# Attention of a diffusion step: weights, weighted keys and values split in two parts, with three part products in place of one product

## The chip, the core and the metric

The kernel runs on one core of a Trainium2 chip. The metric is the device time of one execution in microseconds (us), taken as the median of several. Within the core TensorE (PE in the profile) multiplies matrices and writes to the accumulation memory `ps` of eight banks, VectorE (DVE) and ScalarE (ACT) work element by element, GpSimd (POOL) and SyncE (SP) here mostly start transfers. The engines run side by side and wait for each other by semaphores. Each takes its own instructions in the order in which they are written.

## The reference, cut to what matters

The program computes one layer of a two-mixer backbone for 128 context tokens and 1024 latent tokens: norms, a large input projection (`w_in`), a bidirectional mLSTM ("attention" here), a pooling mixer, gates, an output projection and a gated feed-forward part. All is float32. The change touches the mLSTM, which for each head and direction goes over the tokens in pieces and carries a state `C`:

```python
kv_chunk = jnp.einsum('bhcsk,bhcsv->bhckv', kc * ew[..., None], vc)
...
C_new = a[..., None, None] * C + g[..., None, None] * kv_c
...
wts = jnp.exp(D - m_t[..., None])
qk = jnp.einsum('bhctk,bhcsk->bhcts', qc, kc) * wts
num = jnp.einsum('bhcts,bhcsv->bhctv', qk, vc) + sc[..., None] * jnp.einsum('bhctk,bhckv->bhctv', qc, Cs)
den = jnp.sum(qk, axis=-1) + sc * jnp.einsum('bhctk,bhck->bhct', qc, ns)
```

There are 4 heads, keys have 128 columns and values 256. The kernel uses pieces of 128 tokens, nine of them. A column of ones is put behind the values, so that the same product also gives `den` and the normaliser state: 257 columns.

## The kernel before

**Units and steps.** The input projection is cut into 45 units of 128 output columns (list `mains` of `plan`), each a matrix product over all 1152 tokens in three blocks `b`. From unit `SEG` (the tenth) on, each unit is paired with one attention step. Step `e = 9h + i` is head `h`, piece `i`; unit and step together are called a segment here and named (h, i). A step works on two pieces, one of each direction (`d`), except that i = 0 is the context piece for both directions. So PE has a unit of long products, and at its end the products of the step.

**The two kinds of product.** The products of the projection take float32 operands that have been split: a high part, rounded to the format F32R, and a low part, the rest. One product is then three part products, hi by hi, hi by lo, lo by hi (L1095 to L1097; L1278 to L1280 for value units, whose blocks have 256 columns; L1210 to L1212 with 272 columns). The products of the attention take plain float32; PE does each as two instructions of the trace.

**The step on PE.** `attention_values` (L1246) waits for `att_weights` of its step, then issues for each direction: weights by values, L1262 (`Pt` by `vaug`, 257 columns); for i > 0 scaled queries by state, L1264 (`qs` by `Cst`), added in the same bank; for i < 8 weighted keys by values, L1266 (`k_weighted` by `vaug`), which becomes the new state. After the step come, for i < 5, the score products of the next step (L1243, L1244), then four very small products of the adaptive modulation (L1118), then the next unit.

**The step on DVE.** In the same segment DVE first does the modulation products `ada_products` (L2392, L2396), splits the weights of a later unit (L2175, where a helper makes every low part), adds to the gates of step e + 1 (L2317), and makes the operands of step e in `attention_weights` (L2319): `Pt` (L2334, L2337), `qs` (L2340), `k_weighted` (L2345). The last of them gives `att_weights`. Then `attention_outputs` waits for PE's products and updates the state (L2360) and the outputs (L2364 to L2377).

**The step on ACT.** ACT rounds the high parts of the weights of a later unit (`hi_split`, L1595), copies each finished block of the unit out of the banks (L652 for `qT`, `kT` and `stage`, L1839 for `vaug`), takes the exponential of the gates of step e + 1 (`exps`, L1811), and for i in 1 to 4 caches the scores (L1852). In the segment after a head it also sums squares (L1771).

**What sets the order.** The order of the units is that of `plan`. During head h the units of head h + 1 are computed: values v, v, then queries q, then keys k, then five others (gates and the like). `kT` and `qT` have two buffers each, for even and odd heads. The gates of a step come by transfer into one of `GSLOTS` = 4 slots of `GE`: SP issues them in `gates_load` behind the weight load of a unit and waits before them until the state of the step `GSLOTS` earlier is done. Later loads in SP's queue stand behind that wait.

Of the kernel before, what the change touches and what calls it, by code (L numbers as in the profile page):

```python
# [27 lines left out]
P = 128  # L28
# [10 lines left out]
DK = 128  # L39
DV = 256  # L40
VW = DV + 1
DFF = 2816
NF = DFF // P
NC = NF // 2
# [45 lines left out]
def plan():  # L90

    rest = [("o", j) for j in range(8)] + [("ga", j) for j in range(8)] + [("gb", j) for j in range(8)]
    mains = [("gates", 0), ("q", 0), ("v", 0), ("v", 1)] + [("u", g) for g in range(4)]
    mains += [("k", 0)]
    seg_start = len(mains)
    for h in range(NH):
        seg = []
        if h + 1 < NH:
            seg += [("v", 2 * h + 2), ("v", 2 * h + 3), ("q", h + 1), ("k", h + 1)]
            seg += rest[:5]  # L100
            rest = rest[5:]
        else:
            seg += rest
        mains += seg
    return mains, seg_start


def build(nc, x_prompt, x_sample, state_C, state_n, state_m, c, c_ctx, w_ada, b_ada, g_pre_mix, g_post_mix,
# [7 lines left out]
    NORM_AT[NM - 1] = NH - 1  # L116
    RS = 3
    LS = 5
    GSLOTS = 4
    SEEN = (NT - 1) // 2  # L120
    HALF = SEEN + 1
    KV_BANK = (7, 4)
# [88 lines left out]
    def values_q(h):  # L211

        return unit_done_q(mains.index(("v", 2 * h + 1)))
# [4 lines left out]
    def place(name, shape, dt=F32, at=None):  # L218
        size = int(np.prod(shape[1:])) * (2 if dt == BF16 else 4)
        off = base[0] if at is None else at  # L220
        if at is None:
            base[0] += (size + 31) // 32 * 32
        return nc.alloc_sbuf_tensor_at(name, shape, dt, offset=off)
# [20 lines left out]
    for i in range(2):  # L244
        base_of_head1 = base[0]
        qT[i] = place(f"qT{i}", [P, T])
        kT[i] = place(f"kT{i}", [P, T])
        vaug[i] = place(f"vaug{i}", [P, NT, VW])
        if i == 0:
            SC0 = base[0]  # L250
            work = [place(f"work{j}", [P, T]) for j in range(2)]
        HM1 = base[0]
        hm[i] = place(f"hm{i}", [P, NT, DV])
    stage = [place(f"stage{i}", [P, T]) for i in range(2)]
    base_of_gates = base[0]
    GE = place("GE", [P, GSLOTS, 2, 2, P])
    a_tok = place("a_tok", [P, NT, 2, NH])
    en_tok = place("en_tok", [P, NT, 2, NH])
    ST0 = base[0]
# [1 line left out]
    Cctx = place("Cctx", [P, 2, VW])  # L261
    AT0 = base[0]
    Pt = place("Pt", [P, 2, P])
    k_weighted = place("k_weighted", [P, 2, P])
    qs = place("qs", [P, 2, P])
    SC = place("SC", [P, SEEN, 4, P])
    ada_part = place("ada_part", [P, 2, P])
# [187 lines left out]

    down_in, f_in = [S(f"down_in{n}") for n in range(DR)], [S(f"f_in{n}") for n in range(DR)]
    down_hi_done, down_ready, down_used = S("down_hi_done"), S("down_ready"), S("down_used")
    final_means, final_roots, final_done = S("final_means"), S("final_roots"), S("final_done")
    x1_in = [S(f"x1_in{i}") for i in range(3)]
    last_done = S("last_done")  # L460
    y_stored, y_last = S("y_stored"), S("y_last")
# [178 lines left out]
    def step_tiles(i):  # L640

        return (0, 0) if i == 0 else (i, NT - i)
# [47 lines left out]
    with nc.Block() as block:  # L690
# [396 lines left out]
        def _(pe):  # L1087
# [159 lines left out]
            def attention_values(h, i, d):  # L1247
                e = h * 9 + i
                cx = 0 if i == 0 else (i, NT - i)[d]
                v = h % 2  # L1250

                pe.wait_ge(att_weights, e + 1)
                if i == 0 and d == 0:

                    pe.wait_ge(evac0, values_q(h))
                if i == 1 and d == 0:
                    pe.wait_ge(state_in, 64 * (h + 1))

                if e and d == 0:
                    pe.wait_ge(att_outputs, 2 * e)  # L1260
                    pe.wait_ge(att_state, 2 * e)
                pe.matmul(ps[:, 5 + d, 0:VW], Pt[:, d, :], vaug[v][:, cx, :], start=True, stop=(i == 0))  # L1262
                if i:
                    mm = pe.matmul(ps[:, 5 + d, 0:VW], qs[:, d, :], Cst[:, d, :], start=False, stop=True)  # L1264
                if i < NT - 1:
                    mm = pe.matmul(ps[:, KV_BANK[d], 0:VW], k_weighted[:, d, :], vaug[v][:, cx, :], start=True, stop=True)  # L1266
                mm.then_inc(att_values, 1)

            def value_product(m, half, b):
# [307 lines left out]
        def _(act):  # L1577
# [8 lines left out]
            def hi_split(s):  # L1586

                if s >= S_FF:
                    return ff_hi(s - S_FF)
                n = raw_n(s)  # L1590
                w = unit_width(s)

                act.wait_ge(landed[n % RS], 16 * (n // RS + 1))
                free_slot(act, s)
                act.activation(split_of(s)[0][:, 0:w], raw[:, n % RS, 0:w], ACT.Copy).then_inc(hi_ready, 1)  # L1595
# [161 lines left out]
            def sig(what, d):  # L1757
                w = load_of[(what, d)]
                act.wait_ge(tile_in[w % LS], 16 * (w // LS + 1))
                act.activation(tiles[:, w % LS, :], tiles[:, w % LS, :], ACT.Sigmoid).then_inc(sigmoids_done, 1)  # L1760

            def hm_norm(h):

                act.wait_ge(att_outputs, 18 * (h + 1))
                for t in range(NT):
                    if t:

                        act.wait_ge(head_squares, NT * h + t)

                    out = ps[:, 7, 0:DV] if h == NH - 1 else SC[:, SEEN - 1, 0:2, :].rearrange("p a b -> p (a b)")  # L1770
                    act.activation(out, hm[h % 2][:, t, :], ACT.Square,  # L1771
                                   accum_out=hstat[:, 0, t:t + 1]).then_inc(head_squares, 1)
# [6 lines left out]
            for m, (kind, idx) in enumerate(mains):  # L1779
# [8 lines left out]
                    act.activation(work[j][:, :], work[j][:, :], ACT.Sigmoid).then_inc(o_sigmoid, 1)  # L1788
                if not (kind == "v" and idx % 2):
                    hi_split(m + 2)  # L1790
                q0 = 3 * use_of[("main", m)]
                if m in ADA_AT:
                    j = ADA_AT[m]
# [371 lines left out]
        def _(dve):  # L2165
# [155 lines left out]
            def attention_weights(h, i):  # L2321
                e = h * NT + i
                v, bank = h % 2, 3
                W, E = GE[:, e % GSLOTS, :, 0, :], GE[:, e % GSLOTS, :, 1, :]

                dve.wait_ge(att_exps, e + 1)
                if i < HALF:
                    dve.wait_ge(att_scores, HALF * h + i + 1)
                    part = lambda n: ps[:, bank, n * P:(n + 1) * P]
                else:  # L2330
                    dve.wait_ge(att_cached, SEEN * (h + 1))
                    part = lambda n: SC[:, NT - 1 - i, n, :]
                if 1 <= i < HALF:
                    dve.tensor_tensor(Pt[:, :, :], ps[:, bank, 0:2 * P].rearrange("p (a b) -> p a b", b=P), W, ALU.mult)  # L2334
                else:
                    for d in range(2):
                        dve.tensor_tensor(Pt[:, d, :], part(0 if i == 0 else 1 - d), W[:, d, :], ALU.mult)  # L2337
                if i:
                    for d, cx in enumerate(step_tiles(i)):
                        ins = dve.tensor_tensor(qs[:, d, :], qT[v][:, cx * P:(cx + 1) * P], E[:, d, :], ALU.mult)  # L2340
                for d in range(2 if i < NT - 1 else 0):
                    last = (1 - d) * (P - 1)
                    n = 2 if i == 0 else 2 + d if i < HALF else 3 - d

                    ins = dve.tensor_scalar(k_weighted[:, d, :], part(n), W[:, d, last:last + 1], None, ALU.mult)  # L2345
                ins.then_inc(att_weights, 1)

            def attention_outputs(h, i, d):
# [536 lines left out]
```

## Time and profile before

| what | value |
|---|---|
| time before, median of 3 runs | 1744.5 us (1742.88 to 1747.29) |
| the profiled execution, its own time | 1743.16 us |
| its span in the trace | 1741.3 us |
| PE busy | 1728.4 us, 99% of the span |
| DVE busy | 1197.4 us, 69% |
| ACT busy | 681.6 us, 39% |
| granted clock of PE | 0.999 of full speed |
| attention steps | from about 177 us to 734 us of the span |

The span is what the trace covers; 1.9 us of the profiled execution lie around it. In a row of the timeline the first number is the start in the span and the second the time until the instruction's end. Matmuls overlap, so their duration is longer than their share of PE: what one costs is the distance from its start to the start of the next.

### The profile page before, as it was taken

To read this page: it belongs to the slowest core of one execution; us is meant where nothing else is said; L and a number is where in the kernel's file an instruction comes from. 1 tells how busy PE (TensorE), PEld (TensorE's weight loads), DVE (VectorE), ACT (ScalarE), POOL (GpSimd) and SP (SyncE) were. 2 spreads that over 40 slices of the span, in tenths; PEclk is the share of its full clock that TensorE was granted. 3 is DMA by queue.
4 is the path that set the end of the run, shared out by engine and by line. 5 is a ranking of instruction groups with operands and counts; after the bars stand their busy time and mean duration, and the time that the engine had idled before them with its cause. 6 is when DMAs were issued, how large, how long until landed. Compare 5 with 4: busy or idle time off the path is not lost.

```text
span 1741.3 us, 26886 instructions
## 1 busy us (share of the span) xinstructions
PE 1728.4 (99%) x10432; PEld 1624.4 (93%) x10432; DVE 1197.4 (69%) x2550; ACT 681.6 (39%) x1231; POOL 256.3 (15%) x255
## 2 busy tenths in 40 slices
PE   9999999999999999999999999999999999999998
PEld 3999999999999999999988899999999999888887
DVE  4776655565566566364464579888888888788898
ACT  4543222333144243362243454433434444444354
POOL 1010000100100000010000061343433333100000
PEclk9999999999999999999999999999999999999999
DMA  9215234425434464265232331333322222686876
GB/s 347 64 44 165 68 118 125 126 75 158 105 107 141 138 151 166 91 235 157 98 123 95 121 102 66 97 103 117 94 68 72 70 74 76 208 277 222 266 251 243
DMA packets 216275, 236.17 MB, mean 136 GB/s; under 512 B 11568, under 2 KB 160828, under 8 KB 216148
## 3 DMA queue, kind: packets, MB, share of 16 engines
q1 hardware_dynamic: 200916, 179.54, 33.9%
q0 software_dynamic: 10752, 38.00, 6.5%
q10 hardware_dynamic: 4480, 16.91, 2.4%
q8 instruction: 83, 1.36, 0.3%
q14 instruction: 44, 0.36, 0.1%
HBM read 181.49 MB, written 52.92 MB: 135 GB/s over the span
## 4 chain that ended last, share of the span: by engine, by line
PE 89%; DVE 6%; DMA 2%; ACT 1%; issue 1%; SPq 1%; POOL 1%; DVEq 0%; POOLq 0%; ACTq 0%
PE ps L1455 18%; PE ps L1095 13%; PE ps L1096 13%; PE ps L1097 13%; PE ps L1397 6%; PE ps L1472 4%; PE ps L1473 4%; PE ps L1474 4%; PE ps L1262 2%; PE ps L1266 2%; PE ps L1264 2%; PE ps L1278 2%; PE ps L1280 1%; PE ps L1279 1%; DVE mid_g L2652 1%; DVE up_lo L2175 1%
## 5 line engine op out<-in xcount | busy, mean ns | idle before, releaser
L1095 PE MATMUL ps<-H_hi,ring_hi 128*128 128x384 f32 x1200 | 406.0, 338 | 0.4
L1096 PE MATMUL ps<-H_lo,ring_hi 128*128 128x384 f32 x1200 | 401.2, 334 | 0.0
L1097 PE MATMUL ps<-H_hi,ring_lo 128*128 128x384 f32 x1200 | 401.1, 334 | 0.0
L1095 PEld LDWEIGHTS ps<-H_hi,ring_hi 128*128 128x128 f32 x1200 | 225.4, 188 | 1.9 <-DVE H_lo L2175 1.6
L1096 PEld LDWEIGHTS ps<-H_lo,ring_hi 128*128 128x128 f32 x1200 | 225.5, 188 | 0.3
L1097 PEld LDWEIGHTS ps<-H_hi,ring_lo 128*128 128x128 f32 x1200 | 225.3, 188 | 0.0
L2360 DVE SCALAR_TENSOR_TENSOR Cst<-Cst,GE,ps 128x257 f32<-128x257 f32 x56 | 26.8, 478 | 163.4 <-PE ps L1266 163.4
L1455 PE MATMUL ps<-T_hi,up_hi 128*128 128x288 f32 x608 | 130.6, 296 | 0.7 <-ACT held_g L2010 0.7
L1455 PE MATMUL ps<-T_hi,up_lo 128*128 128x288 f32 x608 | 130.2, 296 | 0.0
L1455 PE MATMUL ps<-T_lo,up_hi 128*128 128x288 f32 x608 | 130.1, 296 | 0.0
L2175 DVE TENSOR_TENSOR up_lo<-up_raw,up_hi 128x512 fp32r<-128x512 f32 x114 | 89.6, 789 | 57.2 <-ACT up_hi L1968 57.2
L1472 PE MATMUL ps<-B_hi,A_hi 128*128 128x512 f32 x308 | 120.1, 390 | 0.4 <-DVE A_lo L2175 0.4
L2396 DVE SCALAR_TENSOR_TENSOR ada_part<-raw,condT,ada_part 128x128 f32<-128x128 f32 x448 | 120.3, 345 | 0.0
L1473 PE MATMUL ps<-B_lo,A_hi 128*128 128x512 f32 x308 | 119.9, 389 | 0.0
L1474 PE MATMUL ps<-B_hi,A_lo 128*128 128x512 f32 x308 | 119.8, 389 | 0.0
L1455 PEld LDWEIGHTS ps<-T_hi,up_hi 128*128 128x128 f32 x608 | 97.8, 189 | 1.7 <-ACT held_g L2010 1.2
L1455 PEld LDWEIGHTS ps<-T_hi,up_lo 128*128 128x128 f32 x608 | 97.9, 189 | 0.0
L1455 PEld LDWEIGHTS ps<-T_lo,up_hi 128*128 128x128 f32 x608 | 97.9, 189 | 0.0
L1455 PE MATMUL ps<-H_hi,up_lo 128*128 128x288 f32 x456 | 97.8, 296 | 0.0
L1455 PE MATMUL ps<-H_hi,up_hi 128*128 128x288 f32 x456 | 97.8, 296 | 0.0
L1455 PE MATMUL ps<-H_lo,up_hi 128*128 128x288 f32 x456 | 97.5, 295 | 0.0
L1968 ACT ACTIVATE up_hi<-up_raw 128x512 fp32r<-128x512 f32 x114 | 68.7, 620 | 69.8 <-POOL up_raw L1052 68.3
(331 smaller groups left out, 3596.7 us busy)
## 6 DMA issues: line engine op xcount, KB each, us to landing
raw<-in_w_in_dram SPq DMA_DIRECT2D x44, 512.0 KB, 4.2
up_raw<-in_w_up_dram SPq DMA_DIRECT2D x38, 512.0 KB, 5.1
w_raw<-in_w_down_dram SPq DMA_DIRECT2D x66, 256.0 KB, 3.3
raw<-in_w_ada_dram SPq DMA_DIRECT2D x32, 512.0 KB, 5.4
X<-z_f SPq DMA_DIRECT2D x44, 256.0 KB, 3.8
GE<-z_gates SPq DMA_DIRECT2D x72, 128.0 KB, 4.1
w_sub<-in_w_down_dram SPq DMA_DIRECT2D x33, 256.0 KB, 3.6
z_w_diff<-w_raw SPq DMA_DIRECT2D x22, 256.0 KB, 2.4
```

What stands on the lines that cost most here:

```text
L1095: pe.matmul(out, whi, xhi, start=first, stop=False)
L1096: pe.matmul(out, whi, xlo, start=False, stop=False)
L1097: return pe.matmul(out, wlo, xhi, start=False, stop=last)
L1262: pe.matmul(ps[:, 5 + d, 0:VW], Pt[:, d, :], vaug[v][:, cx, :], start=True, stop=(i == 0))
L1397: mm = pe.matmul(ps[:, bank + hb, :], x[:, k, tok], w[:, hb * 512:(hb + 1) * 512], start=(n == 0 and first), stop=(n == KD - 1 and last))
L1455: mm = pe.matmul(ps[:, bank + sb, 0:SB], wt[:, w], x[:, k0 + k, cols], start=(k == 0 and n == 0), stop=(k == KD // 2 - 1 and n == 2))
L1472: pe.matmul(out, xhi, whi, start=first, stop=False)
L1473: pe.matmul(out, xhi, wlo, start=False, stop=False)
L1474: return pe.matmul(out, xlo, whi, start=False, stop=last)
L1968: act.activation(up_hi[i][:, :], src, ACT.Copy).then_inc(up_hi_done, 1)
L2175: return dve.tensor_tensor(out, full, hi.bitcast(F32), ALU.subtract)
L2396: ins = dve.scalar_tensor_tensor(out=part, in0=w, scalar=condT[:, cond, k:k + 1], in1=part, op0=ALU.mult, op1=ALU.add)
```

## The change

Weights `Pt`, weighted keys and values are split as the projection's operands are, and the two products that use the values are made of three part products each. The product of queries and state stays plain float32.

- DVE makes `kw_hi` and `kw_lo` in place of `k_weighted`, then `Pt_hi`, `Pt_lo`, and the low part of the values, `v_lo`, after waiting for `v_rounded`. A `link` is a wait of DVE for its own instruction before the next.
- ACT makes the high part of the values of each step, `v_hi`, in `value_rounding`, which waits until PE has used those of the step before. It stands behind the first `hi_split` of the segment and ahead of the copies out of the banks.
- `v_hi` has 258 columns, with the column of ones twice; the low part of the ones is zero, so `v_lo` has 256.
- To make room, `kT` has one buffer, and the key unit moves from the fourth to the eighth place of a head's segments; `GSLOTS` is 3.

```diff
@@ -39,6 +39,7 @@
 DK = 128
 DV = 256
 VW = DV + 1
+VP = DV + 2
 DFF = 2816
 NF = DFF // P
 NC = NF // 2
@@ -96,8 +97,7 @@
     for h in range(NH):
         seg = []
         if h + 1 < NH:
-            seg += [("v", 2 * h + 2), ("v", 2 * h + 3), ("q", h + 1), ("k", h + 1)]
-            seg += rest[:5]
+            seg += [("v", 2 * h + 2), ("v", 2 * h + 3), ("q", h + 1)] + rest[:4] + [("k", h + 1)] + rest[4:5]
             rest = rest[5:]
         else:
             seg += rest
@@ -116,7 +116,7 @@
     NORM_AT[NM - 1] = NH - 1
     RS = 3
     LS = 5
-    GSLOTS = 4
+    GSLOTS = 3
     SEEN = (NT - 1) // 2
     HALF = SEEN + 1
     KV_BANK = (7, 4)
@@ -244,7 +244,12 @@
     for i in range(2):
         base_of_head1 = base[0]
         qT[i] = place(f"qT{i}", [P, T])
-        kT[i] = place(f"kT{i}", [P, T])
+        if i == 0:
+            kT[i] = place("kT", [P, T])
+        else:
+            kT[i] = kT[0]
+            VT0 = base[0]
+            base[0] += 4 * T
         vaug[i] = place(f"vaug{i}", [P, NT, VW])
         if i == 0:
             SC0 = base[0]
@@ -253,7 +258,11 @@
         hm[i] = place(f"hm{i}", [P, NT, DV])
     stage = [place(f"stage{i}", [P, T]) for i in range(2)]
     base_of_gates = base[0]
+    kw_lo = place("kw_lo", [P, 2, P], F32R)
     GE = place("GE", [P, GSLOTS, 2, 2, P])
+    Pt_hi = place("Pt_hi", [P, 2, P], F32R)
+    v_hi = place("v_hi", [P, 2, VP], F32R, at=VT0)
+    v_lo = place("v_lo", [P, 2, DV], F32R, at=VT0 + (8 * VP + 31) // 32 * 32)
     a_tok = place("a_tok", [P, NT, 2, NH])
     en_tok = place("en_tok", [P, NT, 2, NH])
     ST0 = base[0]
@@ -261,7 +270,8 @@
     Cctx = place("Cctx", [P, 2, VW])
     AT0 = base[0]
     Pt = place("Pt", [P, 2, P])
-    k_weighted = place("k_weighted", [P, 2, P])
+    Pt_lo = place("Pt_lo", [P, 2, P], F32R, at=AT0)
+    kw_hi = place("kw_hi", [P, 2, P], F32R)
     qs = place("qs", [P, 2, P])
     SC = place("SC", [P, SEEN, 4, P])
     ada_part = place("ada_part", [P, 2, P])
@@ -1259,11 +1269,16 @@
                 if e and d == 0:
                     pe.wait_ge(att_outputs, 2 * e)
                     pe.wait_ge(att_state, 2 * e)
-                pe.matmul(ps[:, 5 + d, 0:VW], Pt[:, d, :], vaug[v][:, cx, :], start=True, stop=(i == 0))
+                n = d if i else 0
+                pe.matmul(ps[:, 5 + d, 0:VP], Pt_hi[:, d, :], v_hi[:, n, :], start=True, stop=False)
+                pe.matmul(ps[:, 5 + d, 0:DV], Pt_hi[:, d, :], v_lo[:, n, :], start=False, stop=False)
+                pe.matmul(ps[:, 5 + d, 0:VP], Pt_lo[:, d, :], v_hi[:, n, :], start=False, stop=(i == 0))
                 if i:
                     mm = pe.matmul(ps[:, 5 + d, 0:VW], qs[:, d, :], Cst[:, d, :], start=False, stop=True)
                 if i < NT - 1:
-                    mm = pe.matmul(ps[:, KV_BANK[d], 0:VW], k_weighted[:, d, :], vaug[v][:, cx, :], start=True, stop=True)
+                    pe.matmul(ps[:, KV_BANK[d], 0:VP], kw_hi[:, d, :], v_hi[:, n, :], start=True, stop=False)
+                    pe.matmul(ps[:, KV_BANK[d], 0:DV], kw_hi[:, d, :], v_lo[:, n, :], start=False, stop=False)
+                    mm = pe.matmul(ps[:, KV_BANK[d], 0:VP], kw_lo[:, d, :], v_hi[:, n, :], start=False, stop=True)
                 mm.then_inc(att_values, 1)
 
             def value_product(m, half, b):
@@ -1759,6 +1774,22 @@
                 act.wait_ge(tile_in[w % LS], 16 * (w // LS + 1))
                 act.activation(tiles[:, w % LS, :], tiles[:, w % LS, :], ACT.Sigmoid).then_inc(sigmoids_done, 1)
 
+            def value_rounding(h, i):
+
+                v = h % 2
+                if h == 0 and i == 0:
+                    act.wait_ge(g_rows_stored, 32)
+                    act.activation(v_hi[:, :, DV:VP], vaug[0][:, 0:2, DV:VW].to_broadcast([P, 2, VP - DV]), ACT.Copy)
+                else:
+                    act.wait_ge(att_values, 2 * (h * NT + i))
+                if i == 0:
+                    act.wait_ge(evac0, values_q(h))
+                    act.activation(v_hi[:, 0, 0:DV], vaug[v][:, 0, 0:DV], ACT.Copy).then_inc(v_rounded, 1)
+                else:
+                    for d, cx in enumerate(step_tiles(i)):
+                        ins = act.activation(v_hi[:, d, 0:DV], vaug[v][:, cx, 0:DV], ACT.Copy)
+                    ins.then_inc(v_rounded, 1)
+
             def hm_norm(h):
 
                 act.wait_ge(att_outputs, 18 * (h + 1))
@@ -1788,6 +1819,8 @@
                     act.activation(work[j][:, :], work[j][:, :], ACT.Sigmoid).then_inc(o_sigmoid, 1)
                 if not (kind == "v" and idx % 2):
                     hi_split(m + 2)
+                if seg >= 0:
+                    value_rounding(seg // NT, seg % NT)
                 q0 = 3 * use_of[("main", m)]
                 if m in ADA_AT:
                     j = ADA_AT[m]
@@ -2342,7 +2375,19 @@
                     last = (1 - d) * (P - 1)
                     n = 2 if i == 0 else 2 + d if i < HALF else 3 - d
 
-                    ins = dve.tensor_scalar(k_weighted[:, d, :], part(n), W[:, d, last:last + 1], None, ALU.mult)
+                    link(dve.tensor_scalar(kw_hi[:, d, :], part(n), W[:, d, last:last + 1], None, ALU.mult))
+                    dve.scalar_tensor_tensor(out=kw_lo[:, d, :], in0=part(n), scalar=W[:, d, last:last + 1],
+                                             in1=kw_hi[:, d, :].bitcast(F32), op0=ALU.mult, op1=ALU.subtract)
+                if i == NT - 1:
+                    link(ins)
+                link(dve.tensor_copy(Pt_hi[:, :, :], Pt[:, :, :]))
+                sub_hi(Pt_lo[:, :, :], Pt[:, :, :], Pt_hi[:, :, :])
+                dve.wait_ge(v_rounded, e + 1)
+                if i == 0:
+                    ins = sub_hi(v_lo[:, 0, :], vaug[v][:, 0, 0:DV], v_hi[:, 0, 0:DV])
+                else:
+                    for d, cx in enumerate(step_tiles(i)):
+                        ins = sub_hi(v_lo[:, d, :], vaug[v][:, cx, 0:DV], v_hi[:, d, 0:DV])
                 ins.then_inc(att_weights, 1)
 
             def attention_outputs(h, i, d):
```

On PE, at the end of segment (0, 5), there stood before (`vaug_66` is the values of head 0; one direction and the start of the next):

```order
L1097 MATMUL ps<-H_hi,ring_lo 128x384
L1262 MATMUL ps<-vaug_66,Pt 128x257
L1264 MATMUL ps<-Cst,qs 128x257
L1266 MATMUL ps<-vaug_66,k_weighted 128x257
L1262 MATMUL ps<-vaug_66,Pt 128x257
```

and now:

```order
L1107 MATMUL ps<-H_hi,ring_lo 128x384
L1273 MATMUL ps<-v_hi,Pt_hi 128x258
L1274 MATMUL ps<-v_lo,Pt_hi 128x256
L1275 MATMUL ps<-v_hi,Pt_lo 128x258
L1277 MATMUL ps<-Cst,qs 128x257
L1279 MATMUL ps<-v_hi,kw_hi 128x258
L1280 MATMUL ps<-v_lo,kw_hi 128x256
L1281 MATMUL ps<-v_hi,kw_lo 128x258
L1273 MATMUL ps<-v_hi,Pt_hi 128x258
```

Each of the two products by values is three instructions in the order, with the plain float32 product between them. On DVE, in segment (1, 5), the operands of the step were made so before:

```order
L2317 SCALAR_TENSOR_TENSOR GE<-GE,a_tok,mask 128x128 x2
L2337 TENSOR_TENSOR Pt<-SC,GE 128x128 x2
L2340 TENSOR_TENSOR qs<-qT_70,GE 128x128 x2
L2345 TENSOR_SCALAR k_weighted<-SC,GE 128x128 x2
L2360 SCALAR_TENSOR_TENSOR Cst<-Cst,GE,ps 128x257
```

and now:

```order
L2350 SCALAR_TENSOR_TENSOR GE<-GE,a_tok,mask 128x128 x2
L2370 TENSOR_TENSOR Pt<-SC,GE 128x128 x2
L2373 TENSOR_TENSOR qs<-qT_70,GE 128x128 x2
L2378 TENSOR_SCALAR kw_hi<-SC,GE 128x128
L2379 SCALAR_TENSOR_TENSOR kw_lo<-SC,GE,kw_hi 128x128
L2378 TENSOR_SCALAR kw_hi<-SC,GE 128x128
L2379 SCALAR_TENSOR_TENSOR kw_lo<-SC,GE,kw_hi 128x128
L2383 CAST Pt_hi<-Pt 128x256
L2208 TENSOR_TENSOR Pt_lo<-Pt,Pt_hi 128x256
L2208 TENSOR_TENSOR v_lo<-vaug_71,v_hi 128x256 x2
L2405 SCALAR_TENSOR_TENSOR Cst<-Cst,GE,ps 128x257
```

Six instructions have been added between `qs` and the wait for PE's products. On ACT, at the end of the segments of head 0, there stand now, with the key unit in the eighth place and the rounding in each segment:

```order
L662 ACTIVATE kT<-ps 128x384 x2
L1610 ACTIVATE ring_hi<-raw 128x1024
L1790 ACTIVATE v_hi<-vaug_66 128x256 x2
L1830 ACTIVATE modT<-ps,vT 128x2
L662 ACTIVATE stage_73<-ps 128x384
L1844 ACTIVATE GE<-GE 128x2x128
```

The rounding (L1790) stands between the split of a later unit's weights and the copies of this unit's blocks.

## Rows read from the trace of the kernel before

**Rows 1.** Attention stretch: length, busy PE, PEld, DVE, ACT, POOL (x count), clock, DMA.

```profile
170.00:735.00 565.00, 565.00 (x3435) 552.88 (x3434) 327.19 (x1142) 168.93 (x325) 24.00 (x45) 1.00 0.41 120
```

**Rows 2.** Waits in the attention stretch: total, times, longest.

```profile
DVE Cst L2360 <- PE ps L1266: 163.4, 28, 8.7
```

**Rows 3.** Groups of PE by line: line, tiles, shape, count, busy us, mean ns.

```profile
L1262 PE MATMUL ps<-vaug,Pt 128*128 128x257 f32 x144 | 42.9, 379 | 0.0
L1266 PE MATMUL ps<-vaug,k_weighted 128*128 128x257 f32 x128 | 38.2, 379 | 0.0
```

**Rows 4.** Timeline of PE at step (0, 5): start, duration, instruction.

```profile
255.87 0.59 PE L1262 MATMUL ps<-vaug,Pt 128*128 128x257 f32 x2
...
258.46 0.50 PE L1118 MATMUL ps<-ones,ada_part 128*128 128x1 f32 x4
258.83 0.42 PE L1095 MATMUL ps<-H_hi,ring_hi 128*128 128x384 f32 x1
259.09 0.33 PE L1096 MATMUL ps<-H_lo,ring_hi 128*128 128x384 f32 x1
```

**Rows 5.** Timeline of PE in a value unit, part products of 256 columns.

```profile
187.64 0.28 PE L1280 MATMUL ps<-ring_lo,H_hi 128*128 128x256 f32 x1
...
188.48 0.28 PE L1278 MATMUL ps<-ring_hi,H_hi 128*128 128x256 f32 x1
```

**Rows 6.** Timeline of PE early in the span, part products of 272 columns.

```profile
62.39 0.28 PE L1210 MATMUL ps<-vg_hi,H_hi 128*128 128x272 f32 x1
...
63.51 0.29 PE L1210 MATMUL ps<-vg_hi,H_hi 128*128 128x272 f32 x1
```

**Rows 7.** Timeline of PE where plain products meet part products directly.

```profile
704.37 0.60 PE L1266 MATMUL ps<-vaug,k_weighted 128*128 128x257 f32 x2
704.62 0.53 PE L1095 MATMUL ps<-H_hi,ring_hi 128*128 128x384 f32 x1
704.98 0.33 PE L1096 MATMUL ps<-H_lo,ring_hi 128*128 128x384 f32 x1
705.15 0.34 PE L1097 MATMUL ps<-H_hi,ring_lo 128*128 128x384 f32 x1
```

**Rows 8.** Timeline of DVE, segment (0, 5): last operand of the step, next instruction.

```profile
251.08 0.47 DVE L2345 TENSOR_SCALAR k_weighted<-SC,GE 128x128 f32<-128x128 f32 x2
257.37 0.48 DVE L2360 SCALAR_TENSOR_TENSOR Cst<-Cst,GE,ps 128x257 f32<-128x257 f32 x1 [5.81 <-PE ps L1266]
```

**Rows 9.** Timeline of DVE, last operands in segments (0, 2) and (3, 8).

```profile
203.56 0.60 DVE L2345 TENSOR_SCALAR k_weighted<-ps,GE 128x128 f32<-128x128 f32 x2
...
725.10 0.48 DVE L2340 TENSOR_TENSOR qs<-qT,GE 128x128 f32<-128x128 f32 x2
```

**Rows 10.** Timeline of PE, first products of steps (0, 2) and (3, 8).

```profile
207.92 0.60 PE L1262 MATMUL ps<-vaug,Pt 128*128 128x257 f32 x2
...
728.26 0.60 PE L1262 MATMUL ps<-vaug,Pt 128*128 128x257 f32 x2
```

**Rows 11.** Groups of DVE by line and shape in the attention stretch.

```profile
L2345 DVE TENSOR_SCALAR k_weighted<-ps,GE 128x128 f32<-128x128 f32 x38 | 11.4, 340 | 0.0
```

**Rows 12.** Timeline of DVE early in the span: rounding and low part, linked.

```profile
53.81 0.36 DVE L2255 CAST H_hi<-tsc 128x384 fp32r<-128x384 f32 x1 [3.82 <-ACT tsc L1656]
54.21 0.56 DVE L2175 TENSOR_TENSOR H_lo<-tsc,H_hi 128x384 fp32r<-128x384 f32 x1
54.68 0.35 DVE L2255 CAST H_hi<-tsc 128x384 fp32r<-128x384 f32 x1
```

**Rows 13.** Timeline of ACT in segment (1, 5), in brackets its idle time before.

```profile
390.63 0.26 ACT L1797 ACTIVATE modT<-ps,vT 128x2 f32<-128x2 f32 x1 [0.83 <-PE ps L1097]
```

**Rows 14.** Groups of ACT by line in the attention stretch.

```profile
L1811 ACT ACTIVATE GE<-GE 128x256 f32<-128x256 f32 x34 | 14.2, 418 | 48.1 <-DVE GE L2317 48.1
```

**Rows 15.** Timeline of SP's queue in segment (0, 6), the load behind that of gates.

```profile
265.81 0.43 SPq L757 DMA_DIRECT2D raw<-in_w_ada_dram  x1
```

**Rows 16.** Page, transfers: destination, queue, count, size, median us from issue to landing.

```profile
raw<-in_w_ada_dram SPq DMA_DIRECT2D x32, 512.0 KB, 5.4
```

More of the change, by code:

```diff
@@ L457, in build @@
     down_hi_done, down_ready, down_used = S("down_hi_done"), S("down_ready"), S("down_used")
-    final_means, final_roots, final_done = S("final_means"), S("final_roots"), S("final_done")
+    final_means, final_roots, v_rounded = S("final_means"), S("final_roots"), S("v_rounded")
     x1_in = [S(f"x1_in{i}") for i in range(3)]
```

## The prediction

> **What bounds the kernel now.** I read the windows first. In the attention stretch, 170 to 735 us, PE is busy for all 565 us of 565 at full granted clock, DVE for 327 and ACT for 169 [rows 1]. The list of waits says the same from the other side: DVE waits 163.4 us for PE there, before L2360 alone [rows 2], and PE has no wait in its list. So in this stretch time is what PE's instructions take, and another engine matters only if it comes later than PE needs it. PE's own durations can't be summed for this, since matmuls overlap: the groups give 379 ns for one of the two instructions of a product [rows 3]. What an instruction costs is the distance between starts.
>
> **PE: the plain product.** At step (0, 5) six plain products stand from 255.87 to 258.46 us [rows 4]: 2.59 / 6 = 0.432 us each. The groups count the products that go away: 144 / 2 = 72 at L1262 and 128 / 2 = 64 at L1266 [rows 3], 136 in all (28 steps with i in 1 to 7 have four, the 4 steps with i = 0 four, the 4 steps with i = 8 two).
>
> **PE: the three part products.** One of 256 columns takes (188.48 - 187.64) / 7 = 0.120 us [rows 5], in the same form as here: a tile of tokens as weights, 256 columns streaming. One of 272 columns takes (63.51 - 62.39) / 9 = 0.1244 us [rows 6]. For 258 columns I go an eighth of the way from the one to the other: 0.1206. A product becomes 0.1206 + 0.120 + 0.1206 = 0.361 us. The saving is 0.071 us, times 136 = 9.7 us. Bound: with 258 columns at the price of 272 a product takes 0.369, and 136 x 0.063 = 8.6 us remain. All of it lies on the path, since PE has no idle time here.
>
> **PE: changes of format.** The new order puts part products behind plain ones inside a step. The trace of before has that change at each segment's start. Where nothing stands between, the last plain product starts at 704.37 and the second part product of the unit at 704.98 [rows 7]: 0.61 us for one plain product (0.432) and one part product of 384 columns (704.98 to 705.15, 0.17). That leaves 0.01 for the change, so I take 0. The other end of the bound is rows 4, below.
>
> **A rule beside it.** The rows put a part product of 256 columns at 0.120 us. The Trainium skill (TensorE: Matmul & The Clock Gate, Back-to-back issue gap) gives N / 2.4 + 2.5 ns for a lone matmul that is issued warm, 109 ns for 256. By that a product would be an estimated 0.329 us and the saving 14.0 us. Rows 5 have the very form of the new products, so the measurement decides; what remains of it is a rival.
>
> **DVE: is its longer work still hidden?** All new DVE work stands before `att_weights`, for which PE waits at the end of the unit, with the whole step and then every later unit queued behind that wait. The margin is the time from DVE's last operand to PE's first product. In segment (0, 5): 251.08 + 0.47 = 251.55 against 255.87 [rows 8, 4], 4.3 us. I took it for all 36 segments. The smallest are 2.7 us in (3, 8), 725.58 against 728.26, and 3.8 us in (0, 2), 204.16 against 207.92 [rows 9, 10]; the others have 3.9 to 7.5 us. What is added, from the nearest rows:
> - `kw_hi` from a bank, linked: 0.34 as L2345 [rows 11] and about 0.04 for the link, since a linked rounding of 0.36 has 0.40 us to its follower [rows 12]; `kw_lo` 0.26. For two directions 1.28 us in place of the 0.52 of the two L2345 (0.60 with its end [rows 9], less 0.08 that overlaps), so +0.76. I take the same for the steps that read the cache `SC`.
> - `Pt_hi`, 256 columns: the rounding of 384 takes 0.40 to its follower [rows 12]; a third less of columns, about 0.33.
> - `Pt_lo` and two `v_lo`, 256 columns each: the low part of 384 takes 54.68 - 54.21 = 0.47 [rows 12], so about 0.34 each, 1.02 together.
>
> The sum is 2.1 us (for i = 8 without `k_weighted` about 1.4). That is under every margin: 1.7 us are left in (0, 2), 1.3 in (3, 8), some 2 elsewhere. It costs nothing. Bounds: below nothing is excluded, since no work leaves DVE; above, if each of the eight instructions took 0.48 us, the whole duration of a 257-column operation [rows 8], with no overlap, it would be 3.84 less the 0.52 that go, 3.3 us, still under 3.8; in (3, 8) four of them, 1.9 us, under 2.7. DVE's own place after the step is unchanged: it waits 5.81 us for PE in rows 8 and would wait 3.7.
>
> **ACT: is the rounding in time?** Two copies of 256 columns at 0.42 each [rows 14], about 0.8 us per segment, behind the wait for the step before. That step has ended about 2.6 us into the time when ACT has just its next weight split to do, and DVE wants the result only some 8 us later. Queued behind the rounding are the copies of the unit's blocks and the exponentials of the next gates. ACT is closest in the segments with a sigmoid and table load: in (1, 5) it is idle 0.83 us before L1797 [rows 13], which the rounding fills. Cost 0.
>
> **SP: three slots for gates.** With `GSLOTS` = 3 the wait ahead of the gates' loads is for the step after the one it was for, so the loads behind it come a segment's part later. In segment (0, 6) the modulation weights behind it went out at 265.81 [rows 15]. A segment lasts 15.8 us on average: 728.26 - 207.92 over the 33 segments between them [rows 10]. The state behind which those weights now stand is that of step (0, 6), one segment after 255.87 and 3 us for its products, so they go out at about 275. DVE reads them after step (0, 7), near 290. With 5.4 us to landing [rows 16] some 9 us of cover are left. The next input weights wait for the modulation sum of the next segment anyway. Cost 0; without that cover each late load would hold DVE and then PE by what it is late.
>
> **The key unit's new place.** The number of units and their products is unchanged. The keys of head h + 1 are ready before scores (h + 1, 0) if the unit in the eighth place is copied out while the ninth runs, a whole segment of 15.5 us. The last reader of the old `kT` is i = 4. Cost 0.
>
> **The sum.** 1743.16 - 9.7 = 1733.5 us for an execution like the profiled one. That one lay 1.3 us under the median of the runs; for the median, 1744.5 - 9.7 = 1734.8 us. Behind the stretch all engines start earlier by the same amount, and in that part nothing waits for a clock of its own: the transfers are started by the same semaphores.
>
> **Rivals.**
> - A change of format costs. In rows 4, behind the very small plain products, the first part product takes 259.09 - 258.83 = 0.26 us where one of 384 columns takes 0.17 [rows 7], so 0.09 more. The new order adds two such changes in each of 28 steps and one in each of the 4 with i = 8: 60. At 0.087 that is 5.2 us, the saving is 4.5, the time 1740.0. For it speaks that row; against it rows 7, where the change directly behind a full plain product costs nothing, which is the case here. In rows 4 the weight load behind products of one column has nothing to hide it. Chance 10%.
> - DVE becomes the bound. The place is `att_weights`, the price what the added work A exceeds each segment's margin by. Over my 36 margins, with the same A in each, the loss is 3.2 us at A = 4.2, 12.4 at 4.8 and 23 at 5.2. It decides from about A = 4.7, where the gain is gone, and at A = 5.2 the time is 1744.5 - 9.7 + 22.9 = 1757.7 us, slower than before. It would need A 2.5 times my sum, for example through a late `v_rounded`. Rows 2 and 8 speak against it. Chance 8%.
> - A part of it: one kind of segment is late by some tenths to 1.5 us, in all 2 to 4 us, 1737 to 1739. Chance 7%.
> - PE streams the new products faster than rows 5, with a saving near 14 us by 0.103 us a product: for the product to be so short, a part product would take 0.110 us, where all rows have 0.120. The time would be 1730.5. That is the page's rule above. Chance 2%.
> - That the change doesn't do what it says (each part product costs what a plain one does, 0.432 us) would make PE slower by 136 x (1.296 - 0.432) = 117 us; the same helper form in rows 5 excludes it but for 1%, which I count with the slower side.
>
> **Chances and range.** The forecast itself has 72%. A measurement of this kernel can tell about 0.3%, 5.2 us, from no change, so faster means under 1739.3. Faster: 72 + 7 + 2 = 81%. Within 0.3%: the first rival, 10%. Slower: 9%. The range reaches from 1732.5 (the sum, less the 2 us by which medians of few runs wander; the runs before lay from 1742.88 to 1747.29) to 1739.5 (the 8.6 us bound and the 3.2 us of a DVE at A = 4.2 give 1739.1). It leaves out the first rival, the DVE rival and the short one.
>
> **What the profile after would show.** PE busy in the whole stretch, with six part products and a plain one in 1.15 us per direction; part products of L1273 to L1281 at 0.12 us from start to start; no longer distance behind L1277. DVE's last `v_lo` ends 1.3 to 5 us before the step's first product, and its wait before L2405 shrinks by about 2.1 us. Steps with four such products take 0.28 us less, the segment too. It is wrong if a wait of PE for DVE `v_lo` shows, or if the product by L1279 starts over 0.47 us behind L1277.

## The result, and the profile after

| | before | after |
|---|---|---|
| median | 1743.97 us (4 runs, 1742.88 to 1747.29) | 1732.69 us (4 runs, 1731.37 to 1735.03) |
| profiled execution | 1743.16 us | 1731.54 us |
| first to last attention product | 177.4 to 733.3: 556.0 us | 177.5 to 723.2: 545.6 us |
| rest of the span behind it | 1008.0 us | 1006.6 us |

The ratio is 0.9934, 95% interval 0.9922 to 0.9947: 11.5 us faster, between 9.2 and 13.6. The forecast was 9.7 us less, 1734.8 us, with a range from 1732.5. The direction, the place and the mechanism are as forecast. The size is not: the saving of a product was put too low and its error at nothing, so that the median stands 0.2 us from the range's lower edge, and the ratio times the median before (1732.5) and the profiled execution (1731.5) lie on it and under it.

The windows of the changed kernel's attention stretch have the columns of [rows 1]:

```profile
170.00:725.00 555.00, 555.00 (x3575) 550.58 (x3574) 395.83 (x1347) 190.46 (x392) 23.99 (x45) 1.00 0.42 122
```

PE is again busy without a gap, at the full granted clock; DVE's busy time has grown from 327 to 396 us in ten us less. So the stretch is still a sum of PE's instructions. The timeline of PE at the second direction of step (0, 5) answers to [rows 4]:

```profile
255.53 0.28 PE L1281 MATMUL ps<-v_hi,kw_lo 128*128 128x258 f32 x1
255.65 0.28 PE L1273 MATMUL ps<-v_hi,Pt_hi 128*128 128x258 f32 x1
255.77 0.28 PE L1274 MATMUL ps<-v_lo,Pt_hi 128*128 128x256 f32 x1
255.88 0.28 PE L1275 MATMUL ps<-v_hi,Pt_lo 128*128 128x258 f32 x1
256.01 0.59 PE L1277 MATMUL ps<-Cst,qs 128*128 128x257 f32 x2
256.25 0.47 PE L1279 MATMUL ps<-v_hi,kw_hi 128*128 128x258 f32 x1
256.56 0.28 PE L1280 MATMUL ps<-v_lo,kw_hi 128*128 128x256 f32 x1
256.68 0.28 PE L1281 MATMUL ps<-v_hi,kw_lo 128*128 128x258 f32 x1
256.80 0.50 PE L1128 MATMUL ps<-ones,ada_part 128*128 128x1 f32 x4
```

Three part products take 256.01 - 255.65 = 0.36 us, 0.120 each, the ones with 258 columns too. The plain product and the three behind it take 256.80 - 256.01 = 0.79 = 0.43 + 0.36. The start that the row gives for L1279, 0.24 behind L1277, is earlier than its work: its duration of 0.47, where the same product has 0.28 in an order without a plain one ahead of it (below), points to its standing behind the plain product. So one looks at the sum, 1.15 us for a direction, where before there were 2.59 / 2 = 1.30 [rows 4].

DVE's operands in the same segment (to be read against [rows 8]): where DVE starts behind the step before, then from the rounding of the weights to the next instruction:

```profile
240.62 0.48 DVE L2405 SCALAR_TENSOR_TENSOR Cst<-Cst,GE,ps 128x257 f32<-128x257 f32 x1 [3.98 <-PE ps L1281]
...
251.07 0.29 DVE L2383 CAST Pt_hi<-Pt 128x256 fp32r<-128x256 f32 x1
251.40 0.43 DVE L2208 TENSOR_TENSOR Pt_lo<-Pt,Pt_hi 128x256 fp32r<-128x256 f32 x1
251.74 0.76 DVE L2208 TENSOR_TENSOR v_lo<-vaug,v_hi 128x256 fp32r<-128x256 f32 x2
255.85 0.48 DVE L2405 SCALAR_TENSOR_TENSOR Cst<-Cst,GE,ps 128x257 f32<-128x257 f32 x1 [3.35 <-PE ps L1281]
```

The last operand is ready at 252.50, and the step's first product starts at 254.50: a margin of 2.0 us in place of 4.3. The chain from L2405 to that operand takes 252.50 - 240.62 = 11.88 us. Before, it took 251.55 - 241.81 = 9.74, from this start:

```profile
241.81 0.48 DVE L2360 SCALAR_TENSOR_TENSOR Cst<-Cst,GE,ps 128x257 f32<-128x257 f32 x1 [6.39 <-PE ps L1266]
```

DVE still waits 3.35 us for PE behind this step, and in the list of waits 97.2 us in the place of the 163.4 of [rows 2]:

```profile
DVE Cst L2405 <- PE ps L1281: 97.2, 28, 6.2
```

ACT's rounding runs right behind PE's last product of the step before, and nothing in the stretch waits for it:

```profile
257.00 0.73 ACT L1790 ACTIVATE v_hi<-vaug 128x256 fp32r<-128x256 f32 x2 [0.29 <-PE ps L1281]
```

SP's queue, which answers to [rows 15], has the modulation weights at 273.81 in place of 265.81. That is 8.0 us later in the span, and 9.4 later counted from the first product of step (0, 5), 254.50 and 255.87:

```profile
272.95 0.81 SPq L748 DMA_DIRECT2D GE<-z_gates  x2
273.81 0.43 SPq L767 DMA_DIRECT2D raw<-in_w_ada_dram  x1
```

### The profile page after: what moved, and what is told of

It reads as the page before. It is cut to its first block, busy times and chain, and to the rows that moved or that the text cites. A ratio compares the mean times of both kernels' runs of the same rounds, so it can differ in the third digit from the quotient of the medians.

```text
span 1729.7 us, 27434 instructions
## 1 busy us (share of the span) xinstructions
PE 1716.1 (99%) x10568; PEld 1621.7 (94%) x10568; DVE 1265.7 (73%) x2754; ACT 703.4 (41%) x1300; POOL 256.4 (15%) x255
## 4 chain that ended last, share of the span: by engine, by line
PE 93%; DVE 3%; DMA 1%; ACT 1%; SPq 1%; issue 0%; POOL 0%; ACTq 0%; DVEq 0%; POOLq 0%
PE ps L1470 23%; PE ps L1105 13%; PE ps L1107 12%; PE ps L1106 12%; PE ps L1412 6%; PE ps L1487 5%; PE ps L1488 5%; PE ps L1489 5%; PE ps L1277 2%; PE ps L1293 2%; PE ps L1294 1%; PE ps L1295 1%; PE ps L1134 1%; PE ps L1128 1%; DMA adaw<-in_w_ada_dram 1%; PE ps L1220 1%
## 5 line engine op out<-in xcount | busy, mean ns | idle before, releaser
L2405 DVE SCALAR_TENSOR_TENSOR Cst<-Cst,GE,ps 128x257 f32<-128x257 f32 x56 | 26.8, 479 | 97.2 <-PE ps L1281 97.2
```

## The experiments

My theory: the gain is PE's, 136 products times the difference of a plain product and three part products, and everything else is hidden. Rivals: the moves of units and slots give or take something; a change between plain and part products costs; the gain's surplus over the forecast lies behind the stretch; DVE's margin is smaller than it looks. The stretch from the first to the last attention product, read in each profile, is a sharper measure than the whole time, because executions differ by up to 3 us in the start and by 1.6 us behind the stretch.

The start goes with PE's clock. In the profiles of the moves alone, the plain products last and 2.6 us more on DVE, the granted clock stands at 0.5 for 3.4 us near 33 us of the span, with PE busy, and the first attention product starts at 178.9 to 179.1 us. With the keys left plain this happens twice, and it starts at 180.5; in the others it doesn't happen before that product, and it starts at 177.3 to 177.5. In the stretch itself the clock is 1.00 in all but the last kernel. Sorted by granted clock, all executions of before (25) and of the changed kernel (9) average 1742.4 and 1731.7 us at 1.000, 1743.6 and 1732.5 at 0.999, 1744.9 and 1734.7 at 0.998, 1746.3 and 1735.0 at 0.997: 10.2 to 11.3 us apart.

| kernel | median us (runs) | ratio to before, 95% | stretch us | behind it us |
|---|---|---|---|---|
| before | 1744.48 (16) | 1 | 556.0 | 1008.0 |
| changed, again | 1732.64 (5) | 0.9941 (0.9928 to 0.9953) | 545.6 | 1007.4 |
| moves alone | 1744.73 (11) | 1.0000 (0.9991 to 1.0009) | 556.0 | 1008.1 |
| keys left plain | 1738.75 (5) | 0.9969 (0.9956 to 0.9982) | 550.3 | 1007.4 |
| plain products last | 1734.61 (4) | 0.9947 (0.9934 to 0.9961) | 546.1 | 1008.1 |
| 1.0 us more on DVE | 1732.34 (4) | 0.9926 (0.9912 to 0.9941) | 545.7 | 1007.8 |
| 2.6 us more on DVE | 1752.94 (5) | 1.0043 (1.0029 to 1.0057) | 564.5 | 1006.7 |
| two slots | 1896.6 (1) | | 710.8 | 1006.5 |

The last three ran on another occasion, where before had a median of 1745.66 us (8 runs); their ratios are to that. Two slots is a single execution. The first edit below is against the kernel before, the others are against the changed kernel; `...` marks lines left out.

### The changed kernel again

No edit.

> The changed kernel once more, to size what the products saved and what lies outside the attention stretch. My theory: the stretch from the first to the last attention product is 10.3 us shorter than before (545.6 against 556.0 us) in every execution, and the other 1.3 us of the first profile's difference are this execution's clock, so a second profile has them back in part: time 1732 to 1735, 10 to 11 us under before. Rival (the new order or the three gate slots bring something behind the stretch): the part behind the stretch is again 1.3 us shorter than before, time 1731 to 1733.

The stretch came out at 545.6 us to a tenth, and the part behind it at 1007.4 us, between the first profile's 1006.6 and before's 1008.0. Over all kernels of the table that part is 1006.5 to 1008.1 us. So most of what the first profile had beyond the stretch's 10.3 us, 1.3 us, is the spread of executions. A few tenths there from the change aren't excluded: the two profiles without part products stand near the top of that spread (1008.0 and 1008.1), and each is one execution. The ratio of this occasion is 10.3 us under before, with 8.2 to 12.6 as its interval; the two medians are 11.8 apart.

### The moves alone

```diff
-    GSLOTS = 4
+    GSLOTS = 3
...
-            seg += [("v", 2 * h + 2), ("v", 2 * h + 3), ("q", h + 1), ("k", h + 1)]
-            seg += rest[:5]
+            seg += [("v", 2 * h + 2), ("v", 2 * h + 3), ("q", h + 1)] + rest[:4] + [("k", h + 1)] + rest[4:5]
...
-        kT[i] = place(f"kT{i}", [P, T])
+            kT[i] = kT[0]
```

> Only the moves: one buffer for the keys, the key unit in the eighth place, three gate slots; the products, their operands and ScalarE are as before. My theory: PE's work is that of before, no load comes late, so the time is that of before, 1743 to 1745 us, and the attention stretch is 556.0 us. Rival (the moves give the 1.3 us that the products don't explain): 1742.5 or less with a stretch near 556 and a shorter part behind it. Rival (three slots cost): over 1745.5, PE waits in the stretch.

The time is that of before within 0.1%, and so is the stretch. In this kernel, too, L1273 is the plain product. Its line in the trace (count, durations, first and last start; the last start is that of a product's second instruction, 0.2 us behind its first):

```profile
L1273 PE MATMUL ps<-vaug,Pt x144: 377/379/383, 178.9 to 735.1; 128*128 128x257 f32 x144
```

The memory is laid out as in the changed kernel. The moves give nothing and cost nothing: the room in memory is free in time.

### Keys left plain

```diff
-                    pe.matmul(ps[:, KV_BANK[d], 0:VP], kw_hi[:, d, :], v_hi[:, n, :], start=True, stop=False)
-                    pe.matmul(ps[:, KV_BANK[d], 0:DV], kw_hi[:, d, :], v_lo[:, n, :], start=False, stop=False)
-                    mm = pe.matmul(ps[:, KV_BANK[d], 0:VP], kw_lo[:, d, :], v_hi[:, n, :], start=False, stop=True)
+                    mm = pe.matmul(ps[:, KV_BANK[d], 0:VW], k_weighted[:, d, :], vaug[v][:, cx, :], start=True, stop=True)
```

> The changed kernel with the weighted keys left plain: 72 products by part products, 64 plain by k_weighted and vaug. The split of the weights and of the values stays, the split of the keys is gone. My theory: each product saves 0.073 to 0.076 us, so the stretch is 72/136 of 10.3 us = 5.5 us shorter than before, 550.5 us, and the time about 1738.4. Rival (a change of format costs 0.087 us but something else pays for it): here the format changes within a step fall from 60 to 60 by the plain keys product next to the plain state product, so a price per change would not show, and the gain would follow the products alone too; only a gain far from 72/136 (under 4 or over 7 us in the stretch) speaks for a part that isn't per product.

```profile
L1273 PE MATMUL ps<-v_hi,Pt_hi x72: 282/284/473, 180.5 to 730.8; 128*128 128x258 f32 x72
```

DVE makes `k_weighted` again in place of `kw_hi` and `kw_lo`. The stretch is 550.3 us, 5.7 under before for 72 of the 136 products: 0.079 us each, against 0.076 for all (10.3 / 136). The gain goes with the number of products. With the remaining 64 products comes 4.7 us more, 0.073 each.

### Plain products last

```diff
+                late = i and not (h == NH - 1 and i == NT - 1)
-                if i:
+                if i and not late:
                     mm = pe.matmul(ps[:, 5 + d, 0:VW], qs[:, d, :], Cst[:, d, :], start=False, stop=True)
...
-                mm.then_inc(att_values, 1)
+                if not late:
+                    mm.then_inc(att_values, 1)
+                elif d:
+                    for d2 in range(2):
+                        pe.matmul(ps[:, 5 + d2, 0:VW], qs[:, d2, :], Cst[:, d2, :], start=False, stop=True).then_inc(att_values, 1)
```

> The changed kernel with the two plain state products of a step put behind all its part products (in all steps but the last), so that a step has no change from plain to part products inside. DVE's first result of a step comes 0.7 us later. My theory: such a change costs nothing, the stretch stays at 545.6 us and the time at that of the changed kernel within 1 us; DVE's margin before PE needs the operands falls from about 2.0 to 1.3 us and stays positive. Rival (a change of format costs 0.087 us): 60 changes fewer, stretch 540.4 us, time 5 us less.

The stretch is 546.1 us, not the 540.4 of the rival, so a change from a plain to a part product is free. Here twelve part products stand in a row (timeline of PE, step (0, 5)):

```profile
256.11 0.28 PE L1273 MATMUL ps<-v_hi,Pt_hi 128*128 128x258 f32 x1
...
257.55 1.03 PE L1287 MATMUL ps<-Cst,qs 128*128 128x257 f32 x4
258.42 0.50 PE L1128 MATMUL ps<-ones,ada_part 128*128 128x1 f32 x4
```

Twelve part products take 1.44 us, 0.120 each, and two plain products 0.87, 0.43 to 0.44 each, as the rows round to a hundredth. The step takes 2.31 us, in the changed order 2.30. The median is 2 us higher than the changed kernel's, where I had expected 1 at most. The intervals overlap. Between the two profiles the stretch gives 0.5 us, the part behind it 0.7 and the start 1.6, and in the start this profile has the 3.4 us at half the clock that the other doesn't. So I read no cost of the order from the median, and at most half a microsecond from the stretch.

### More work on DVE

```diff
-                link(dve.tensor_copy(Pt_hi[:, :, :], Pt[:, :, :]))
+                [link(dve.tensor_copy(Pt_hi[:, :, :], Pt[:, :, :])) for _ in range(4)]
```

and `range(9)` in the second kernel.

> The changed kernel with three more copies of the same rounding of the weights on DVE in each step: 3 x 0.33 = 1.0 us more work before the operands are ready. In the profile of the changed kernel the margins from DVE's last operand to PE's first product are 1.05 us in (3, 8), 1.5 in (0, 2) and 1.85 or more in the others. My theory: all of it is hidden, time 1732 to 1734, stretch 545.6 us. Rival (DVE's work already leaks into PE's time): up to 36 us slower.

> The same with eight more copies, 8 x 0.33 = 2.64 us. My theory: in each segment PE is late by what 2.64 exceeds its margin, which over the 36 margins sums to 12.8 us (21 segments late), so the stretch is 558.4 us and the time about 1745.5, that of the kernel before. Rival (a late step is made up later, or delays further ones): clearly under 8 or over 20 us more than the changed kernel.

With 1.0 us more per step nothing happens: stretch 545.7 us. DVE's margin is real, and in (3, 8) it is used up: the last operand is ready at 717.89 and L1273 starts at 717.95. With 2.64 us more the stretch is 564.5 us, 18.8 us longer, where I had expected 12.8. PE's timeline at step (0, 6) shows one part of the difference:

```profile
273.57 0.33 PE L1106 MATMUL ps<-H_lo,ring_hi 128*128 128x384 f32 x1
273.74 0.34 PE L1107 MATMUL ps<-H_hi,ring_lo 128*128 128x384 f32 x1
274.60 0.39 PE L1273 MATMUL ps<-v_hi,Pt_hi 128*128 128x258 f32 x1 [0.52 <-DVE v_lo L2208]
274.82 0.28 PE L1274 MATMUL ps<-v_lo,Pt_hi 128*128 128x256 f32 x1
```

DVE's last operand is ready at 274.55. Without the wait L1273 would start at 273.91; it starts 0.69 us later, and then takes 0.22 us to its follower in place of 0.12. So a late step costs the overshoot (2.64 - 2.01 = 0.63), about 0.05 to get going and 0.10 for the first product: 0.15 us more than my sum. In the trace 24 steps start 0.05 or 0.06 us behind DVE's last operand (I had counted 21; the margins have 24 under 2.64, with the same sum of 12.8 us), so this is 3.6 us. The other part is a step that delays the next. In the segment (h, 2) DVE scales the finished head between the operands and the outputs. Its timeline in (1, 2):

```profile
352.86 2.45 DVE L2467 TENSOR_SCALAR hm<-hm,hstat 128x256 f32<-128x256 f32 x9
355.23 0.48 DVE L2405 SCALAR_TENSOR_TENSOR Cst<-Cst,GE,ps 128x257 f32<-128x257 f32 x1
```

L2405 has no wait any more: DVE is behind PE, whose first products of that step (from 353.00 on) were done by 354.3. From that step to the next PE takes 16.83 us in place of 15.45, in (2, 2) the same, which is 0.9 more than the next step's own overshoot and its 0.05; in (3, 2) it is 0.4 more. That makes 2.2 us, and 12.8 + 3.6 + 2.2 = 18.6 of the 18.8. My margins were taken one by one, and that holds only while DVE waits for PE in each segment.

### Two slots for the gates

```diff
-    GSLOTS = 3
+    GSLOTS = 2
...
-    GE = place("GE", [P, GSLOTS, 2, 2, P])
+    GE = place("GE", [P, 3, 2, 2, P])
```

`GE` keeps its room, and the two slots used are its second and third, so nothing moves in memory.

> The changed kernel with two slots for the gates in place of three. The weights of the modulation stand in SP's queue behind the wait for a free slot, so they go out one more segment later, right when DVE wants them. My theory: each lands about 5.7 us after DVE reaches it (0.9 us before, two issues and 5.1 us to landing after), of which a margin of about 2 is covered, some 3.7 us in about 31 segments: 115 us more, time about 1848, and DVE waits for the transfer raw<-in_w_ada_dram. Rival (three slots had no cover left and cost already, or two are enough): a price near 0, or of a whole segment each.

The waits are those expected (list of waits: total, times, longest):

```profile
DVE ada_part L2437 <- DMA raw<-in_w_ada_dram: 200.1, 30, 11.9
...
PE ps L1273 <- DVE v_lo L2208: 114.2, 28, 11.2
```

The load behind the wait for a slot comes one segment too late, and PE waits 114.2 us, for which I had said 115. That the sums agree is in part luck: I had 31 waits of 3.7 us, and there are four of 9.3 to 11.2 (the second step of each head, 39 us) and 24 of 3.1 on average. And the whole is 164 us slower than the changed kernel, 165 in the stretch. The rest is PE's clock for the most part. Here is the granted clock of the windows 305 to 308 and 308 to 314 us, with PE's timeline. The clock falls at 304.9, near the end of a wait of 3.79 us:

```profile
305.00:308.00 3.00, 2.63 (x10) 2.45 (x11) 0.40 (x2) 0.00 (x0) 0.00 (x0) 0.50 0.18 72
308.00:314.00 6.00, 6.00 (x38) 5.95 (x38) 2.58 (x10) 0.00 (x0) 0.00 (x0) 0.97 0.27 74
```

```profile
305.37 0.58 PE L1273 MATMUL ps<-v_hi,Pt_hi 128*128 128x258 f32 x1 [3.79 <-DVE v_lo L2208]
305.75 0.41 PE L1274 MATMUL ps<-v_lo,Pt_hi 128*128 128x256 f32 x1
305.96 0.42 PE L1275 MATMUL ps<-v_hi,Pt_lo 128*128 128x258 f32 x1
...
308.89 0.28 PE L1280 MATMUL ps<-v_lo,kw_hi 128*128 128x256 f32 x1
309.00 0.28 PE L1281 MATMUL ps<-v_hi,kw_lo 128*128 128x258 f32 x1
```

Behind the wait a part product takes 0.21 us, and 3 us later 0.12 again. In the stretch the clock stands at half 25 times, 126 us together, and in 94 of them PE works.

PE's time adds up like this. A wait in the list counts from the end of PE's last product, 0.17 us later than the next would have started (above, 0.52 us are listed for a start that is 0.69 late), and the first product behind it takes 0.10 more. So the 28 waits stand for 114.2 + 28 x 0.27 = 122 us, and 43 of the 165 remain for the clock: 0.46 us for each of the 94 worked at half. This doesn't say that a full clock would give back all 43, since where PE waits for DVE at a segment's end, a faster unit would wait longer. One pair of segments shows how much it is there: from step (0, 7) to the next, with 3.16 us at half the clock, PE takes 19.22 us; from (2, 7), at full clock, 17.96. That is 1.26 us, where 3.16 x 0.46 is 1.45.

## Where the prediction held, and the step that failed

**What bounds the kernel: right.** PE is busy for all 555 us of the stretch after, and the gain came with the number of products replaced.

**The saving per product, the step that failed.** The prediction has "0.071 us, times 136 = 9.7 us". The stretch shows 10.3 us in both profiles of the changed kernel, 0.076 per product. The steps show where it was lost. Before, a step with six plain products takes 2.601 us from its first start to the start of what follows, on average over the 26 such steps whose follower the trace gives: 0.4335 each. I had 0.432, from a single step whose ends are rounded to a hundredth. In the changed kernel the 28 steps with two plain and twelve part products take 2.299 us; without 0.867 for the plain ones that is 0.358 for three part products. I had 0.361, since I put the 258 columns a bit above 256, and they cost the same or less. So the saving in a step is 0.302 us for four products, 0.0755 each. A third of the missing 0.6 us comes from the plain product and two thirds from the part products.

**The range, which gave this term no error on its low side.** Its lower end stands 2.3 us under the forecast, all of it for the wandering of medians. The upper end stands 4.7 us above, for costs that would all be losses. The term's own error took 0.6 us. The other 1.2 us of this result (ratio 11.5 us, stretch 10.3) is the wandering of this set of runs, as far as the runs tell: at equal granted clock the two kernels are 10.2 to 11.3 us apart. The rows used would have given a bound: with a hundredth of reading error at one end each, 2.60 / 6 and three times 0.83 / 7, the saving is 0.078 us a product and 10.6 us in all, and the lower end 0.9 us deeper.

**Changes of format: right.** They are free, as [rows 7] showed; the 0.09 us of the rival came from a part product behind very small products [rows 4], and the plain-last order showed that it doesn't carry over.

**DVE: right in the sum, short in the margin.** Added were 11.88 - 9.74 = 2.14 us, forecast 2.1; for i = 8 they were 1.47, forecast 1.4. What I left out is that a faster PE asks earlier. DVE starts when the first direction's products are done, so the saving of the second, 0.15 us, comes off its time, and the margins shrink by 2.3. So (0, 2) has 1.5 us where I said 1.7, and (3, 8) 1.04 where I said 1.3, which was also my least value for the profile after. DVE's wait takes the segment's whole saving of 0.32 us (15.55 to 15.23) besides: 3.35 us, not 3.7. The rival's price was too low as well: added work of 2.1 + 2.64 = 4.8 us, for which it had a loss of 12.4, cost 18.8, since a late step costs 0.15 us extra and can pass its lateness on. At the median that kernel is 7.3 us slower than before.

**ACT and SP: right.** 0.73 us of rounding per segment with no one waiting; the modulation weights at 273.8, forecast about 275. That the cover is under a segment is what two slots showed.

**The rule beside it.** The trace has 0.120 us for a part product of 256 columns, before and after. By the rule for a lone matmul in the Trainium skill (TensorE: Matmul & The Clock Gate, Back-to-back issue gap), 109 ns, the gain would have been an estimated 14.0 us and the time 1730.5. No line of part products with 256 or 258 columns is that short on average here (0.118 us or more from start to start), and the stretch excludes it.

## What to carry to other kernels

Where PE has no idle time, price a change of products by distances between starts, averaged over all steps of the trace and not taken from one, since a thousandth of a microsecond counts a hundredfold; and give the term its own error in both directions. Work added on another engine is free up to its margin, but the margin shrinks by what PE gains, and it must be read segment by segment as a chain: once an engine has no wait left, lateness is passed on. A shorter ring of slots costs nothing until the load behind its wait is needed at once; with one slot less than that DVE waited about a transfer's time to landing in nearly every segment (4.6 to 7.3 us, 11 to 12 in four of them), and a stretch at half the clock came with most of PE's waits.

## What the runs showed of the hardware

- With two slots, PE's granted clock was at half (1.2 in place of 2.4 GHz) for 3.4 us from the end of a wait of 3.79 us on, and part products took 0.21 us in place of 0.12. Over the stretch PE worked 94 us at half the clock, which cost it about 43 of the 165 us. The 17 waits of 0.2 to 1.5 us of the kernel with 2.64 us more on DVE left the granted clock at 1.00.
- In four of the nine profiles the clock was also at half for 3.4 us once or twice near the start, with PE busy, and the first attention product came 1.5 or 3 us later.
- After a wait of 0.5 us the first part product took 0.22 us to its follower in place of 0.12.
- A part product of 258 columns costs what one of 256 does, 0.120 us in the rows, while 272 take 0.1244 [rows 6]. Plain and part products may follow each other in any order: 2.30 us for a step in turns, 2.31 with the plain ones last.
